# Scans ahead of the adding of sums, and one-pass gates for remote groups 1 to 4

## The chip, the cores and the metric

One Trainium2 chip, eight cores, one program on each, every core with its own tokens and no exchange between them. The metric is the device time of the slowest core in microseconds (us). TensorE is the matmul engine, VectorE, ScalarE and GpSimd work on tiles, SyncE (SP) issues most DMAs. Each engine runs its instructions in order and waits on semaphores.

## The reference, cut to what matters

One encoder layer on a prompt of 512 and a sample of 2048 tokens of width 1024. The part in question is the gated linear attention:

```python
x = layer_norm(x, ln_in_g, ln_in_b)
gq, gk, gv, gg, glr, nq, nk, nv = split(x @ w_in)
la = log_sigmoid(lr @ w_gate + b_gate) / 16       # lr: 16 columns per direction of glr
b = cumsum(la)                                    # along the tokens of a chunk
o = causal(q*exp(b) @ (k*exp(-b)).T) @ v + q*exp(b) @ state
state = exp(b_last) * state + (k*exp(b_last - b)).T @ v
```

It runs in both directions. Behind it come neighbourhood attention, the output projection, a layer norm, a gated convolutional MLP and a last layer norm.

## The kernel before, in words

Six cores share the sample and two the prompt: each owns 342 tokens (344 with its edges). A core that starts in the middle of a sequence needs the state that all tokens outside its own bring in. It computes this state itself from 15 tiles of 114 remote tokens, taken as NG = 5 groups of three tiles. It never projects their values: it sums (decayed key) times (normalised token) over the group, `kx`, and multiplies the sum by the value weights once at the end. The order on each engine is written out by hand, one function per engine, with semaphores between them.

For a group g the steps are: normalise its tiles (`measure_x` and `level_x` on VectorE, `root_x` and `scale_x` on ScalarE, `centre_x` and `shift_x` on GpSimd); transpose them on TensorE (`turn`), and write the transposed tile out of PSUM as a rounded high part (`turn_hi`, ScalarE) and a low part (`turn_lo`, VectorE); project to the 16 low-rank columns (`remote_low_rank`, 16 matmuls); copy that out of PSUM (`copy_low_rank`, ScalarE); multiply by the gate weights (`gate`, one per pair p of heads); soften (log-sigmoid by absolute value, exponential and logarithm: `soften_part`, `end_soften`, ScalarE); scan along the tokens (VectorE, line 1073); project the keys (24 matmuls per pair, `three_pass`); multiply keys by decay (line 1091, `kd`), transpose the product (line 1497), split it into high (line 742, ScalarE) and low (`kd_lo`, line 1098, VectorE); and sum `kx` (36 matmuls of 512 columns in three passes). `add_sums(g, p)` on VectorE adds pair p's half of the group's sums into an area in SBUF that is kept per direction.

A product in float32r takes one pass and rounds its operands; the kernel splits an operand in a high and a low part and takes three passes where it needs more. The gate is an exception: its operands are plain float32 (33 rows: 32 low-rank rows and one row that masks the tokens that don't count).

The groups overlap. TensorE's loop body for g turns the three tiles of group g + 1 between the key projections of g, then runs the low rank of g + 1 between the two transposes of `kd`, and the two gates of g + 1 inside the `kx` matmuls of g. The second and third tiles are turned into the banks that held the `kx` sums of group g - 1: `turn` waits at line 1378 for `kx_read`, which `add_sums` counts up. VectorE's body for g is: scan, late tiles (windows, `NORMED_LATE`), `add_sums(g - 1, 1)`, `turn_lo` of the next tiles with the two `kd` products, two `kd_lo`, three `measure_x` with two `level_x` (`NORMED_IN`), `add_sums(g, 0)`.

After group 4 come seven window tiles (the core's own tokens and their neighbourhood, tiles 15 to 21, "windows 0 to 6"), turned between and behind the last `kx` matmuls, then the low rank of the own tokens (line 1529) and the own query and key units (line 1537, four units of 24 matmuls, unit 1 behind window 6's turn, unit 2 behind the low part of all windows). On VectorE the sums are meanwhile multiplied by the layer norm's gain (`gain_sums`, two operations on two SBUF tensors each) and get its shift (`shift_sums`, also two each), while GpSimd makes the low parts of the weights (`split_lo`, line 432) after ScalarE's high parts (line 425).

## Time and profile before

| | us |
|---|---|
| median of 3 runs | 716.11 (715.64 to 717.07) |
| profiled execution, own time | 716.13 |
| its span on the slowest core (core 1) | 714.0 |
| TensorE busy in the span | 669.5 (94%) |
| VectorE, GpSimd, ScalarE busy | 353.4, 350.4, 334.1 |
| chain of waits, by engine | PE 82%, DVE 8%, ACT 4%, issue 4%, DMA 1% |

PE is TensorE, DVE VectorE, ACT ScalarE, POOL GpSimd. The chain follows the work that ended last back from the end. The remote stage is the first 137 us, its end and the start of the own tokens' work reach to about 173 us. A busy engine in a row of the timeline is shown with the start of the row, its length, and in brackets the idle time before it.

### The profile page before, as it was taken

What the parts mean: (1) busy time and instruction counts of PE and PEld (TensorE: products, weight loads), DVE (VectorE), ACT (ScalarE), POOL (GpSimd) and SP (SyncE); (2) the same over time, 40 slices, a digit from 0 to 9 for tenths busy, and PEclk for the clock granted to TensorE, in tenths of its full rate; (3) what the DMA queues carried; (4) which work ended last, traced back from release to release, by engine and by line L of the source; (5) the groups of instructions that cost most, each with busy time, mean ns of one, the idle gap of its engine ahead of it and who ended that gap; (6) DMA issues with size and microseconds to landing.
All of it is one profiled execution on the core that took longest, in us unless ns stands there. A gap on an engine that the chain in (4) does not pass through costs nothing.

```text
span 714.0 us, 9909 instructions; the slowest of 8 cores (710.1 to 714.0 us)
## 1 busy us (share of the span) xinstructions
PE 669.5 (94%) x3906; PEld 570.7 (80%) x3906; DVE 353.4 (49%) x573; ACT 334.1 (47%) x607; POOL 350.4 (49%) x163
## 2 busy tenths in 40 slices
PE   3999999989999999998989996999999999999995
PEld 2778877868878998775656775999999999877763
DVE  5777895693219200015883238366666666400018
ACT  3757767634262522137775232545555455422210
POOL 1356697747234634212004150477777777755640
PEclk9999999999999999996999998899999999999998
DMA  8943200523422213213741401444344443434302
GB/s 227 246 152 79 78 1 2 168 88 114 143 90 90 88 60 118 88 48 99 228 136 59 140 30 58 149 148 148 126 147 141 143 150 121 142 126 143 119 31 79
DMA packets 25264, 81.13 MB, mean 114 GB/s; under 512 B 3469, under 2 KB 4190, under 8 KB 25218
## 3 DMA queue, kind: packets, MB, share of 16 engines
q1 hardware_dynamic: 24886, 80.21, 35.5%
q8 instruction: 31, 0.51, 0.3%
q10 hardware_dynamic: 332, 0.29, 0.2%
q14 instruction: 15, 0.12, 0.1%
HBM read 76.27 MB, written 2.81 MB: 111 GB/s over the span
## 4 chain that ended last, share of the span: by engine, by line
PE 82%; DVE 8%; ACT 4%; issue 4%; DMA 1%; POOLq 0%; POOL 0%; DVEq 0%; SPq 0%; ACTq 0%
PE ps L110 24%; PE ps L112 23%; PE ps L111 23%; PE ps L1390 2%; DVE stats L973 2%; PE ps L1399 1%; PE ps L1400 1%; ACT big L864 1%; PE ps L1716 1%; PE ps L1649 1%; ACT big L873 1%; PE ps L1424 1%; PE ps L1721 1%; DMA big<-in_x_remote 1%; ACT big L882 1%
## 5 line engine op out<-in xcount | busy, mean ns | idle before, releaser
L432 POOL TENSOR_TENSOR w_split<-w_raw,w_split 128x1024 fp32r<-128x1024 f32 x94 | 229.8, 2449 | 193.6 <-ACT w_split L425 193.6
L425 ACT ACTIVATE w_split<-w_raw 128x1024 fp32r<-128x1024 f32 x94 | 99.1, 1054 | 108.0 <-PE ps L112 105.1
L110 PE MATMUL ps<-mid_r,w_split 128*128 128x344 f32 x352 | 113.7, 323 | 2.8 <-DVE mid_r L1341 2.8
L111 PE MATMUL ps<-mid_r,w_split 128*128 128x344 f32 x352 | 113.2, 322 | 0.0
L112 PE MATMUL ps<-mid_r,w_split 128*128 128x344 f32 x352 | 113.1, 321 | 0.0
L110 PE MATMUL ps<-w_split,big_r 128*128 128x512 f32 (+2 forms) x260 | 103.5, 398 | 2.1 <-POOL w_split L432 1.6
L112 PE MATMUL ps<-w_split,big_r 128*128 128x512 f32 (+2 forms) x260 | 102.4, 394 | 0.0
L111 PE MATMUL ps<-w_split,big_r 128*128 128x512 f32 (+2 forms) x260 | 102.3, 393 | 0.0
L110 PEld LDWEIGHTS ps<-mid_r,w_split 128*128 128x128 f32 x352 | 67.0, 190 | 3.1 <-DVE mid_r L1341 3.1
L111 PEld LDWEIGHTS ps<-mid_r,w_split 128*128 128x128 f32 x352 | 67.0, 190 | 0.0
L112 PEld LDWEIGHTS ps<-mid_r,w_split 128*128 128x128 f32 x352 | 67.0, 190 | 0.0
L110 PEld LDWEIGHTS ps<-w_split,big_r 128*128 128x128 f32 (+2 forms) x260 | 46.1, 177 | 16.7 <-POOL w_split L432 2.0
L112 PEld LDWEIGHTS ps<-w_split,big_r 128*128 128x128 f32 (+2 forms) x260 | 46.0, 177 | 14.4
L111 PEld LDWEIGHTS ps<-w_split,big_r 128*128 128x128 f32 (+2 forms) x260 | 46.1, 177 | 13.6
L1348 DVE SCALAR_TENSOR_TENSOR qk_area<-ps,conv,qk_area 128x342 f32<-128x342 f32 x44 | 25.2, 574 | 63.8 <-ACT qk_area L944 63.8
L1362 DVE TENSOR_TENSOR qk_area<-qk_area 128x342 f32<-128x342 f32 x22 | 54.4, 2471 | 2.4 <-DVE qk_area L1350 0.4
L1294 DVE SCALAR_TENSOR_TENSOR kx_area<-kx_area,ps 128x512 f32<-128x512 f32 (+1 forms) x12 | 8.2, 680 | 86.9 <-PE ps L112 86.7
L112 PE MATMUL ps<-big_r,w_split 128*128 128x344 f32 (+2 forms) x140 | 47.6, 340 | 0.0
L110 PE MATMUL ps<-big_r,w_split 128*128 128x344 f32 (+1 forms) x128 | 42.9, 335 | 0.0
L111 PE MATMUL ps<-big_r,w_split 128*128 128x344 f32 (+1 forms) x128 | 42.9, 335 | 0.0
L1178 DVE COPY mid<-ps 128x512 f32<-128x512 f32 x3 | 1.9, 683 | 80.9 <-PE ps L112 80.9
L432 POOL TENSOR_TENSOR mid_r<-w_raw,mid_r 128x1024 fp32r<-128x1024 f32 x5 | 11.7, 2354 | 60.5 <-ACT mid_r L425 60.5
(212 smaller groups left out, 1308.0 us busy)
## 6 DMA issues: line engine op xcount, KB each, us to landing
w_raw<-in_w_units SPq DMA_DIRECT2D x100, 512.0 KB, 3.3
big<-in_bias SPq DMA_DIRECT2D x24, 304.0 KB, 3.7
big<-in_x_remote SPq DMA_DIRECT2D x9, 448.0 KB
w_split_x<-in_x_window SPq DMA_DIRECT2D x6, 512.0 KB, 12.3
vg_area<-in_x_remote SPq DMA_DIRECT2D x6, 448.0 KB
qk_area<-vg_area SPq DMA_DIRECT2D x4, 344.0 KB, 5.2
gains<-in_ln_g SPq DMA_DIRECT2D x2, 512.0 KB, 5.8
gains<-in_ln_b SPq DMA_DIRECT2D x2, 512.0 KB, 7.0
```

The costliest lines, as they stand in the source:

```text
L110: pe.matmul(out, lh, rh, start=first, stop=False)
L111: pe.matmul(out, lh, rl, start=False, stop=False)
L112: return pe.matmul(out, ll, rh, start=False, stop=last)
L425: act.activation(w_of(n)[0], raw_of(n), ACT.Copy).then_inc(w_hi, 1)
L432: pool.tensor_tensor(lo, raw_of(n), hi.bitcast(F32), ALU.subtract).then_inc(w_lo, 1)
L864: act.activation(p_of, p_of, ACT.Exp, bias=nmax[0:rows, i:i + 1], scale=-1.0, accum_out=psum_p[0:rows, i:i + 1]).then_inc(p_done, 1)
L873: act.activation(pt[:, n % 4, 0:4, 0:rows], ps[:, 4 + n % 2, :].rearrange("p (k q) -> p k q", k=4)[:, :, 0:rows], ACT.Copy).then_inc(pt_ac ...
L973: dve.bn_stats(stats[0:rows, L % SRING, half, :], tile[:, half * HALF:(half + 1) * HALF]).then_inc(stat_done, 1)
L1294: dve.scalar_tensor_tensor(x1[0:rows, t, cols], x1[0:rows, t, cols], ALPHA, ps[0:rows, banks[t][half], :], ALU.mult, ALU.add).then_inc(add ...
L1348: dve.scalar_tensor_tensor(to, ps[:, j % 8, 0:OWN], conv[:, fc, part, 0:1], to, ALU.mult, ALU.add).then_inc(tap_prev, 1)
L1362: dve.tensor_tensor(prod[:, fc % 2, :], taps[:, 2 * fc % 4, :], taps[:, (2 * fc + 1) % 4, :], ALU.mult).then_inc(prod_done, 1)
L1390: mm = pe.transpose(ps[:, turn_bank(T) + half, k * rows:(k + 1) * rows], x_tile[T][0:rows, kc * P:(kc + 1) * P], ident[0:rows, 0:rows])
```

## The change

For groups 1 to 4 the gate becomes one float32r matmul over 97 stacked rows. The low rank's rounded high rows stand twice (rows 0 to 31 and 64 to 95) and its low rows once (32 to 63); the weights hold the rounded gate weights in rows 0 to 63, their low part in rows 64 to 95, and the masking row is row 96. Group 0 keeps the plain float32 gate with its own small table. The weights for groups 1 to 4 are loaded by SP behind tile 4, copied to float32r once by ScalarE, and their low part is made once by GpSimd. The scan of group g + 1 stands on VectorE ahead of `add_sums(g, 0)`, which moves to the head of the next loop body; `end_soften` stands ahead of the third `root_x`; and behind the loop the low parts of windows 3 and 4 stand ahead of `gain_sums(0)`. Some semaphores are merged.

```diff
-            sp.dma_start(outside[0], row[:, 0:(NG - 1) * GRP]).then_inc(rows_in, 16)
-            sp.dma_start(outside[1], row[:, (NG - 1) * GRP:]).then_inc(rows_in, 16)
-            for T in range(3, XPLACES):
+            sp.dma_start(outside[0], row[:, 0:GRP]).then_inc(rows_in, 16)
+            for T in range(3, 5):
                 load_x(T)
+            sp.dma_start(outside[1], row[:, GRP:]).then_inc(wg_in, 16)
+            sp.dma_start(wg_raw[0:3 * LR_ROWS], a["wg_sel"][0:3 * LR_ROWS, 1:NG]).then_inc(wg_in, 16)
+            sp.dma_start(wg_raw[OUT_ROW], a["wg_sel"][OUT_ROW, 1:NG]).then_inc(wg_in, 16)
+            sp.dma_start(wg_low, a["wg_sel"][0:LR_ROWS, 1:NG]).then_inc(wg_in, 16)
+            for T in range(5, XPLACES):
+                load_x(T)
...
             split_lo(pool, 1)
-            pool.wait_ge(first_gains_in, 32)
+            pool.wait_ge(w_lo, 2)
+            pool.wait_ge(lr_hi, 2)
+            pool.tensor_tensor(wg_sel[LAST], wg_low, wg_sel[LAST].bitcast(F32), ALU.subtract).then_inc(lr_lo, 1)
+            pool.wait_ge(lr_lo, 2)
+            pool.wait_ge(gains_in, 32)
...
             def copy_low_rank(g):
                 act.wait_ge(lr_ready, g + 1)
-                act.activation(lr_r[g][0:2 * LOWRANK, :], ps[0:2 * LOWRANK, LR_BANK, 0:GRP], ACT.Copy).then_inc(lr_read, 1)
+                act.activation(lr_r[g][0:LR_ROWS, :], ps[0:LR_ROWS, LR_BANK, 0:GRP], ACT.Copy).then_inc(lr_read, 1)
+                if g:
+                    act.wait_ge(lr_read, 2 * g)
+                    act.activation(lr_r[g][LAST, :], lr_r[g][0:LR_ROWS, :].bitcast(F32), ACT.Copy).then_inc(lr_read, 1)
...
-            act.dma_start(wg_sel, a["wg_sel"]).then_inc(sel_in, 16)
+            act.dma_start(wg_first, a["wg_sel"][2 * LR_ROWS:3 * LR_ROWS + 1, 0]).then_inc(sel_in, 16)
...
             end_soften(0)
+            act.wait_ge(wg_in, 16 * 4)
+            act.activation(wg_sel[0:3 * LR_ROWS + 1], wg_raw[0:3 * LR_ROWS + 1], ACT.Copy).then_inc(lr_hi, 1)
+            act.activation(outside_r, outside[1], ACT.Copy).then_inc(lr_hi, 1)
...
                     soften_part(g + 1, 1)
+                    end_soften(g + 1)
                     for T in NORMED_IN[g][2:3]:
                         root_x(T)
-                    end_soften(g + 1)
...
+            def scan_gates(g):
+                dve.wait_ge(soft_step, 6 * (g + 1))
...
+            def low_rank_lo(g):
+                dve.wait_ge(lr_read, 2 * g)
+                dve.tensor_tensor(lr_r[g][LOW], ps[0:LR_ROWS, LR_BANK, 0:GRP], lr_r[g][0:LR_ROWS].bitcast(F32),
+                                  ALU.subtract).then_inc(lr_rest, 1)
...
             for g in range(NG):
                 tiles = next_tiles(g)
...
+                if g == 0:
+                    scan_gates(g)
                 else:
+                    add_sums(g - 1, 0)
...
                 for p in range(NPAIR):
+                    if p and g < NG - 1:
+                        low_rank_lo(g + 1)
                     dve.wait_ge(kd_hi, NPAIR * g + p + 1)
...
-                if g == NG - 1:
-                    turn_lo(WINDOWS[2])
-                add_sums(g, 0)
+                if g < NG - 1:
+                    scan_gates(g + 1)
+            turn_lo(WINDOWS[2])
+            add_sums(NG - 1, 0)
...
+            turn_lo(WINDOWS[3])
+            turn_lo(WINDOWS[4])
             gain_sums(0)
...
-            turn_lo(WINDOWS[3])
-            turn_lo(WINDOWS[4])
             shift_sums(0)
...
             def gate(g, p):
-                pe.wait_ge(lr_read, g + 1)
+                pe.wait_ge(lr_read, 2 * g + 1)
+                need(pe, lr_rest, g)
+                if g:
+                    pe.wait_ge(lr_lo, 2)
                 need(pe, kd_lo, NPAIR * (g - 1) + p + 1)
-                pe.matmul(ps[:, z_bank(g, p), 0:GRP], wg_sel[:, g, p * P:(p + 1) * P], lr_r[g],
+                cols = slice(p * P, (p + 1) * P)
+                w = wg_sel[0:3 * LR_ROWS + 1, g - 1, cols] if g else wg_first[:, cols]
+                pe.matmul(ps[:, z_bank(g, p), 0:GRP], w, lr_r[g],
                           start=True, stop=True).then_inc(z_ready, 1)
```

`scan_gates(g)` holds the two scans of lines 1067 to 1074 as they were.

## Rows read from the trace of the kernel before

**Rows 1.** Timeline of PE, group 1 (start, length, engine, line, operation, tiles, count).
```profile
63.64 0.33 PE L1399 MATMUL ps<-big_r,mid_r 128*32 128x342 f32 x1
63.80 0.32 PE L1400 MATMUL ps<-big_r,mid_r 128*32 128x342 f32 x1
...
66.93 0.84 PE L1424 MATMUL ps<-qk_area 33*128 33x342 f32 x2
67.70 0.50 PE L110 MATMUL ps<-w_raw_r,mid_r 114*128 114x512 f32 x1
68.04 0.39 PE L111 MATMUL ps<-vg_area_r,mid_r 114*128 114x512 f32 x1
```
**Rows 2.** Timeline of PE, turns and first key matmuls, groups 1 to 3.
```profile
57.66 1.72 PE L1390 MATMUL ps<-ident,big 114*128 114x114 f32 x16
...
82.36 0.97 PE L1390 MATMUL ps<-ident,big 114*128 114x114 f32 x8 [0.39 <-issue]
...
102.33 0.42 PE L110 MATMUL ps<-big_r,mid_r 128*128 128x342 f32 x1 [0.98 <-DVE mid L1073]
...
108.36 0.97 PE L1390 MATMUL ps<-ident,vg_area 114*128 114x114 f32 x8 [1.21 <-issue]
```
**Rows 3.** Timeline of DVE, groups 0 to 2.
```profile
55.48 2.46 DVE L1025 TENSOR_SCALAR kx_area<-ps,early 128x1024 f32<-128x1024 f32 x2
...
66.86 0.56 DVE L1098 TENSOR_TENSOR w_split<-ps,mid_r 114x384 fp32r<-114x384 f32 x1 [2.19 <-ACT mid_r L742]
...
72.96 2.47 DVE L1027 SCALAR_TENSOR_TENSOR kx_area<-ps,early,kx_area 128x1024 f32<-128x1024 f32 x2
...
79.83 2.43 DVE L1027 SCALAR_TENSOR_TENSOR kx_area<-ps,early,kx_area 128x1024 f32<-128x1024 f32 x2
```
**Rows 4.** Timeline of ACT, group 1, from the low-rank copy to softening.
```profile
66.01 0.45 ACT L644 ACTIVATE qk_area<-ps 32x342 f32<-32x342 f32 x1 [1.46 <-PE ps L1400]
66.36 0.47 ACT L742 ACTIVATE mid_r<-ps 114x384 fp32r<-114x384 f32 x1
...
71.15 0.51 ACT L657 ACTIVATE ps<-ps,bg_neg 128x342 f32<-128x342 f32 x1
...
72.84 0.77 ACT L663 ACTIVATE mid<-mid 128x684 f32<-128x684 f32 x1
```
**Rows 5.** Timelines of ACT, DVE, PE and POOL, group 0; last, one wide ACT copy.
```profile
37.53 1.00 ACT L640 ACTIVATE big_r<-ps 128x456 fp32r<-128x456 f32 x2 [0.42 <-PE ps L1390]
...
38.12 1.17 DVE L1006 TENSOR_TENSOR big_r<-ps,big_r 128x456 fp32r<-128x456 f32 x2 [0.24 <-ACT big_r L640]
...
39.87 0.40 PE L1399 MATMUL ps<-big_r,mid_r 128*32 128x342 f32 x1
...
35.27 7.12 POOL L569 TENSOR_TENSOR big_r<-big,w_raw_r 114x1024 fp32r<-114x1024 f32 x3 [9.37 <-PE ps L1390]
...
208.80 1.36 ACT L803 ACTIVATE kx_area<-kx_area 128x1376 f32<-128x1376 f32 x1
```
**Rows 6.** Timelines of DVE, POOL and ACT, after the last group.
```profile
145.32 4.57 DVE L1116 TENSOR_TENSOR kx_area<-kx_area,gains 128x1024 f32<-128x1024 f32 x2
...
145.36 3.44 POOL L432 TENSOR_TENSOR w_split<-w_raw,w_split 128x1024 fp32r<-128x1024 f32 x1 [0.56 <-ACT w_split L425]
153.83 3.47 POOL L432 TENSOR_TENSOR w_split<-w_raw,w_split 128x1024 fp32r<-128x1024 f32 x1 [5.02 <-ACT w_split L425]
...
146.22 1.09 ACT L640 ACTIVATE big_r<-ps 128x512 fp32r<-128x512 f32 x2 [0.94 <-PE ps L1390]
```
**Rows 7.** Timeline of PE, window 5's turn and the first own unit.
```profile
151.00 1.17 PE L1390 MATMUL ps<-ident,w_split_x 128*128 128x128 f32 x8 [2.28 <-DVE big_r L1006]
...
156.80 0.32 PE L110 MATMUL ps<-big_r,w_split 128*128 128x344 f32 x1
```
**Rows 8.** Busy time by stretches: length, PE, PEld, DVE, ACT, POOL, granted clock, DMA share, GB/s.
```profile
4.00:6.00 2.00, 0.00 (x0) 0.00 (x0) 0.00 (x0) 0.00 (x0) 0.00 (x0) 1.00 0.96 243
...
152.00:156.00 4.00, 3.47 (x15) 2.58 (x13) 4.00 (x6) 1.75 (x3) 2.17 (x1) 0.62 0.00 0
```

More of the change, by code:

```diff
@@ L139, in encoder @@
         kx_area = sb("kx_area", [P, 4640])
-        qk_area = sb("qk_area", [P, 2 * GLA_H * M])
+        with ExitStack() as sooner:
+            qk_area = sooner.enter_context(nc.sbuf_tensor("qk_area", [P, 2 * GLA_H * M], F32))
+        qk_area_r = sb("qk_area_r", [P, 2 * GLA_H * M], F32R)
         with ExitStack() as sooner:
@@ L206, in encoder @@
                   split[:, WT // 2, 1, 0:GT * NPAIR * P].rearrange("p (t n) -> p t n", t=GT)]
[L207 to L212 removed]
+        LR_ROWS = 2 * LOWRANK
+        LOW, LAST = slice(LR_ROWS, 2 * LR_ROWS), slice(2 * LR_ROWS, 3 * LR_ROWS)
+        OUT_ROW = slice(3 * LR_ROWS, 3 * LR_ROWS + 1)
+        wg_raw = cut(qk_area, 0, NG - 1, NPAIR * P)
+        wg_sel = cut(qk_area_r, 0, NG - 1, NPAIR * P)
+        wg_first = kx_area[0:LR_ROWS + 1, (NG - 1) * NPAIR * P:NG * NPAIR * P]
+        at = (NG - 1) * NPAIR * P
+        lr_r = [qk_area[0:LR_ROWS + 1, at:at + GRP]]
+        lr_r += [qk_area_r[0:3 * LR_ROWS + 1, at + g * GRP:at + (g + 1) * GRP] for g in range(1, NG)]
+        outside = [qk_area[LR_ROWS:LR_ROWS + 1, at:at + GRP], qk_area[OUT_ROW, at + GRP:at + NG * GRP]]
+        outside_r = qk_area_r[OUT_ROW, at + GRP:at + NG * GRP]
+        assert at + NG * GRP <= 2 * GLA_H * M
         kx = cut(kx_area, 0, 2, NPAIR * D)
@@ L1012, in split_x_lo @@
                 dve.tensor_tensor(x_lo[T][0:GR, :], x, x_hi[T][0:GR, :].bitcast(F32), ALU.subtract).then_inc(x_split_lo, 1)
+            def scan_gates(g):
+                dve.wait_ge(soft_step, 6 * (g + 1))
+                if g:
+                    dve.wait_ge(carried, g)
+                else:
+                    dve.wait_ge(set_done, 3)
+                for p in range(NPAIR):
+                    dve.tensor_tensor_scan(er[:, p, 1:GRP + 1], ps[:, z_bank(g, p), 0:GRP], er[:, p, 1:GRP + 1], er[:, p, 0:1],
+                                           ALU.add, ALU.add).then_inc(scanned, 1)
+            def low_rank_lo(g):
+                dve.wait_ge(lr_read, 2 * g)
+                dve.tensor_tensor(lr_r[g][LOW], ps[0:LR_ROWS, LR_BANK, 0:GRP], lr_r[g][0:LR_ROWS].bitcast(F32),
+                                  ALU.subtract).then_inc(lr_rest, 1)
             def add_sums(g, p):
@@ L1066, in _ @@
                 tiles = next_tiles(g)
-                dve.wait_ge(soft_step, 6 * (g + 1))
-                if g:
-                    dve.wait_ge(carried, g)
-                else:
-                    dve.wait_ge(set_done, 3)
-                for p in range(NPAIR):
-                    dve.tensor_tensor_scan(er[:, p, 1:GRP + 1], ps[:, z_bank(g, p), 0:GRP], er[:, p, 1:GRP + 1], er[:, p, 0:1],
-                                           ALU.add, ALU.add).then_inc(scanned, 1)
+                if g == 0:
+                    scan_gates(g)
+                else:
+                    add_sums(g - 1, 0)
                 for T in NORMED_LATE[g - 1] if g else ():
@@ L1946, in layouts @@
         places = bias_places(core)
-        gates_of = np.stack([np.concatenate([gates[d], gates[d], np.full((1, NPAIR * P), MASKED, np.float32)]) for d in side],
+        gates_of = np.stack([np.concatenate([gates[d]] * 6 + [np.full((1, NPAIR * P), MASKED, np.float32)]) for d in side],
                             axis=1)
```

35 lines of the change are left out of this document (16 added, 19 removed).

## The prediction

> **What bounds the kernel now.** I read the chain of waits first (82% TensorE), then the timelines of each engine over the remote stage (30 to 137 us) and its end (137 to 173 us), because the change touches only these. In the remote stage each of five groups passes through the same loop, and the question is which engine closes it.
>
> TensorE nearly fills groups 0 and 1. It then idles 0.39 us in group 2 and 0.98 + 1.21 us in group 3 [rows 2]. The first of these, and by its place the third, ends when VectorE has added the second half of the previous group's sums: `turn` of a group's third tile needs `kx_read`. VectorE's side of group 2 has no gap [rows 3]: from the second `kd_lo` at 66.86 it measures three tiles and levels two, adds the first half (72.96), scans, measures two late tiles and adds the second half, ending at 79.83 + 2.43 = 82.26; the turn starts at 82.36. From that turn to the next low-rank copy TensorE works without a gap (turn, 24 key matmuls, transposes, 16 low-rank matmuls, about 7.6 us). So in groups 2 and 3 the loop is: low-rank copy, `kd` split, VectorE's unbroken row, turn, keys, low rank. TensorE has little room there, but is not what is late. In group 1 the sums end at 55.48 + 2.46 = 57.94 and the third tile's turn, the second half of the 16 transposes from 57.66, starts at 58.44: 0.5 us of slack [rows 2, 3].
>
> **The gates.** Low-rank matmuls of the same 342 columns follow each other at 63.80 - 63.64 = 0.16 us. A gate starts at 66.93 and the next matmul at 67.70, whose own successor comes 0.34 us later, 0.1 more than between the 512-column matmuls that follow (0.23) [rows 1]: 0.87 in all, a little more with the change into it. No row has a one-pass gate of 97 rows; bounds are 0.16 (the low-rank matmul) and 0.95 (as now). I take 0.2, nearest to the low-rank row, a saving of 0.75 each, 1.5 us a group, 6.0 over four groups. It reaches the end only where TensorE is what is late.
>
> **What the gates now wait for.** After the low-rank copy (0.45 us) ScalarE makes a second copy of the same width, which waits for the first, ahead of the second `kd` copy. Today that copy starts 0.35 us after the low-rank copy [rows 4]; now it waits 0.45 + 0.03, then 0.37 more: 0.5 us later. Behind it on VectorE stands the second `kd_lo`, and behind that the whole row above. VectorE's own low part (0.56 us at most, as the `kd_lo` of rows 3 is wider) falls into its 2.19 us wait there, free; without that cover it would cost 0.5. The first gate waits for it: copy end 0.45 + 0.55 us after the low rank, against 0.7 + 0.33 us of matmuls in between, a stall of about 0.1.
>
> **Scans before sums.** The row keeps its length, only its order changes, so the second half of the sums ends no earlier. In group 2 VectorE reaches 72.96 free; the scan needs the end of softening. With the third root put behind it, softening ends at 71.15 + 0.51 + twice 0.77 (exponential and logarithm of 684 columns) = 73.2, and with the waits between them 73.3 [rows 4], so VectorE now idles 0.35 us where it had the sums to do. The early scan does remove the 0.98 us wait for keys, but TensorE then stands at the turn of the third tile instead. The periods become: group 1, whose slack was 0.5, +0.5 + 0.35 - 0.5 = +0.35; group 2, +0.85; group 3, where VectorE is later (TensorE's idles are larger) and softening has more time, +0.5. Together +1.7, with idles of roughly 1.9, 2.7 and 3.8 us before the third turn. Bounds: 0 (the copy hidden) and +2.6 (0.85 three times).
>
> **Group 0.** The two new copies on ScalarE stand between the softening and the turning of tile 3. Between 0.77 us for 684 columns [rows 4] and 1.36 for 1376 [rows 5] the first (1024) costs 1.0, the second (1368, one row) 1.35; together 2.25 after overlap. ScalarE had 0.42 us idle before tile 5's copy, and VectorE's low part ended at 39.29, 0.58 before the low rank at 39.87 [rows 5]. 2.25 - 0.42 - 0.58 is 1.25; I take +1.0, since tile 5 itself is turned a little later anyway. Bounds 0 and 2.25. GpSimd's extra subtraction (2.4 us, as its three, 7.12 in all) fits into the 9.37 us it waits [rows 5]; its waits for gains and copies delay the three by under 2 us, and the last is wanted at 45.
>
> **Loads.** SP issues four loads, some 0.53 MB, ahead of tiles 5 to 8 (one earlier load goes). At 243 GB/s [rows 8] that is 2.2 us for tiles not measured before 28 us: hidden; if not, up to 2.2. ScalarE's queue loads 132 KB less while the first tile lands, at most 0.54 us at that rate; I take -0.3 of 0 to -0.54.
>
> The Trainium skill, "DMA: Bandwidth & Descriptors", section "Queues, rings and completion order", says each DMA engine takes turns between the queues with work. By that rule the table shares the first tile's time and the whole 0.54 would come off; no run here shows that split yet, and the sum would be 0.24 lower.
>
> **Group 3's sums and the end.** After the last low rank TensorE has no turn of a third tile to wait for and is what is late; the two gates give back 1.5 - 0.1 = -1.4.
>
> At the end, TensorE stands 2.28 us before window 5's turn until 151.00 [rows 7], as VectorE makes the window low parts behind `gain_sums`. With two of them ahead, the turn comes at 148.7, the own low rank at 149.6 and, at the full clock (16 matmuls of 0.16), its end at 152.1; now the first own unit starts at 156.80 [rows 7]. Units of 24 matmuls take 3.8 us and window 6's turn 0.7, so the third unit would be ready at 160.4 instead of 165.1. But it needs window 6's low part, VectorE's late. Operations of VectorE on two SBUF tensors shut out GpSimd and are shut out by it: the pair of `gain_sums` begun at 145.32 took 4.57 us and the split begun at 145.36 beside it 3.44 [rows 6]. With the split's usual 2.4 (the three of rows 5) that is first gain 1.15, split until 148.8, second gain: one after the other. Followed from 145.3: windows 3 and 4 until 148.0 (ScalarE gives window 4 at 147.31), gains 150.4, sides 150.8, first shift 152.1. The split that follows window 5's turn by 2.83 us (153.83 after 151.00) is ready at 151.5 and goes between the two shifts: 154.5, second shift 155.7, window 5 157.0, sums 159.4. Now the next splits, ready after window 6's turn at 155.9, stand ahead of each gain: 160.5, gain 161.7, split 164.1, gain 165.3, window 6 at 166.0. So the third unit starts at 166.0, **+0.9** against 165.1, after an idle of 5.2 us. Bounds: -4.7 (no meeting with GpSimd) and +0.9.
>
> **The clock.** After the 2.28 us idle and a further short one, the granted clock averaged 0.62 in 152 to 156 [rows 8]: part of the stretch at 1.2 GHz instead of 2.4, 4 x 0.38 = 1.5 us lost. The 1.21 us idle left it at full. I charge 1.5 us for the idle of 3.8 us in group 3 and 1.5 for that of 5.2, nothing for 1.9 and 2.7. Bounds 0 and 4.5.
>
> The Trainium skill, "TensorE: Matmul & The Clock Gate", section "HAM oscillation — how this bites in real kernels", has the clock fall again at each wait in a broken matmul stream. Were group 2's idle to count too, the sum would be 1.5 higher.
>
> **Sum** on the profiled execution's own 716.13 us (span 714.0 and 2.1 around it; the median of the runs is 716.11): -0.3 + 1.0 + 1.7 - 1.4 + 0.9 + 3.0 = +4.9, **721.0 us**.
>
> **Rivals.** *The end runs clear.* If the two-tensor operations do not meet GpSimd's splits, the third unit starts 4.7 us sooner, the end decides, and the idle with its 1.5 goes: -0.3 + 1.0 + 1.7 + 1.5 - 1.4 - 4.7 = -2.2, 713.9 (712.4 at the full clock in group 3). For it: the stall of 2.28 and the slow low rank do go. Against it: the times of turn and split are tied to each other, so the meeting is no accident. It decides once VectorE begins the second of the first shifts before GpSimd's split is ready, 0.6 us sooner than followed. *The stalls leave the clock alone*: 721.0 - 3.0 = 718.0, and with one meeting less (2.4) 715.6. For it: the stalls are single ones. *TensorE is the bound all along.* Then the groups give 1.5 each instead of costing: -0.3 + 1.0 - 6.0 + 0.9 + 1.5 = -2.9, 713.2. Against it the idles of rows 2, each ended by VectorE. *The gates are no cheaper*: 1.4 more, 722.4.
>
> **Chances.** Forecast 0.46, clear end 0.19, clock untouched 0.22, TensorE bound 0.07, gates no cheaper 0.06. About 0.2% (1.4 us) can be told from no change. Slower: 0.46 + 0.06 + half of 0.22 less a little, 0.62; faster: 0.19 + 0.07 less a little, 0.24; same 0.14. The range reaches from the clear end (713.0) to the forecast with a third drop of the clock and 1.0 more in group 0 (723.6). The likeliest case alone spans 718.5 to 723.6.
>
> **What would show it.** Right: second `kd` copies 0.5 us further behind the low-rank copy; scans right behind softening with VectorE idle before them; no wait for `scanned`, but idles of 2 us or more before each third tile's turn; low clock after group 3's; the own low rank at full clock; a long idle before the third own unit, ended by window 6's low part, beside slow `gain_sums`. Wrong: TensorE without gaps through groups 1 to 3, or gates of 0.7 us, or window 6's low part done before TensorE asks for it.

## The result: slower by 0.9%, and where the time went

The changed kernel takes 724.0 us (median of four runs, 721.66 to 725.06) against 716.6; the ratio is 1.0094 [1.0078, 1.0110], 6.7 us slower by the ratio and 7.4 by the medians. The forecast was 721.0 with a range of 713.0 to 723.6; the ratio gives 722.9, and the median by itself lies 0.4 above the range. Medians and ratios leave out executions in which the cores of one die ran at a lower granted clock than those of the other; f4 below had no others, so only cores 4 to 7 are read there. The changed kernel's profiled execution took 724.48 us, its span on core 0 is 722.4. The page gives less TensorE and no new busy engine; the chain of waits has lost TensorE and gained ScalarE and "issue":

```profile
PE 666.1 (92%) x3898; PEld 573.9 (79%) x3898; DVE 359.2 (50%) x577; ACT 338.9 (47%) x613; POOL 351.3 (49%) x164
...
PE 77%; DVE 9%; ACT 7%; issue 5%; DMA 1%; POOLq 0%; POOL 0%; DVEq 0%; SPq 0%; ACTq 0%
```

A loop whose stages overlap is best compared by one mark per turn. I took the start of ScalarE's low-rank copy of each group, and at the end the first low part that VectorE makes of the turned sums. The differences, as means over the eight cores (a core's start varies by 2 us, the differences hardly), show each stage by itself. Group 0 is from group 0's copy to group 1's, and so on:

| us | group 0 | group 1 | group 2 | group 3 | group 4 and end | sum |
|---|---|---|---|---|---|---|
| before | 17.8 | 23.4 | 24.0 | 26.0 | 62.4 | 153.6 |
| after | 19.3 | 23.6 | 25.8 | 28.3 | 64.1 | 161.0 |

The stages differ by 7.4 us, the start of the first copy by -0.4 (24.4 and 23.9), so the last mark stands 7.0 later; behind it both run alike (534.4 and 534.7 to the end). Each stage in the trace of after:

**Gates.** They are as cheap as forecast. On the timeline of PE (start, length, engine, line, operation, tiles, count) the first takes until 45.87, 0.24 us, against 0.87 for the plain one [rows 1]; the next matmul behind the second starts 0.16 after it.

```profile
45.63 0.39 PE L1468 MATMUL ps<-qk_area_r 97*128 97x342 f32 x1
45.87 0.40 PE L110 MATMUL ps<-w_raw_r,mid_r 114*128 114x512 f32 x1
...
47.26 0.32 PE L1468 MATMUL ps<-qk_area_r 97*128 97x342 f32 x1
```

**Group 0.** ScalarE's two copies last 1.04 and 1.35 us, VectorE waits 2.14 behind them, and the low rank starts at 41.84, with a wait of 1.49 that it did not have [rows 5]:

```profile
32.10 1.04 ACT L714 ACTIVATE qk_area_r<-qk_area 97x1024 fp32r<-97x1024 f32 x1
33.16 1.35 ACT L715 ACTIVATE qk_area_r<-qk_area 1x1368 fp32r<-1x1368 f32 x1
...
36.12 0.81 DVE L1021 TENSOR_SCALAR vg_area<-vg_area,agg,rstd 114x1024 f32<-114x1024 f32 x1 [2.14 <-ACT rstd L629]
...
41.84 0.34 PE L1437 MATMUL ps<-big_r,mid_r 128*32 128x342 f32 x1 [1.49 <-DVE big_r L1030]
```

**Groups 1 to 3.** The second key copy (L766) starts 0.99 behind the low-rank copy instead of 0.35 [rows 4], and the second `kd_lo` (L1135) waits for it:

```profile
68.15 0.45 ACT L662 ACTIVATE qk_area_r<-ps 32x342 fp32r<-32x342 f32 x1 [1.48 <-PE ps L1438]
68.63 0.49 ACT L665 ACTIVATE qk_area_r<-qk_area_r 32x342 fp32r<-32x342 f32 x1
69.14 0.49 ACT L766 ACTIVATE mid_r<-ps 114x384 fp32r<-114x384 f32 x1
...
69.67 0.56 DVE L1135 TENSOR_TENSOR w_split<-ps,mid_r 114x384 fp32r<-114x384 f32 x1 [0.53 <-ACT mid_r L766]
```

All that TensorE saves, and more, it then spends in front of the third tile's turn, which had 0.39 and 1.21 us there, and none in group 1 [rows 2]:

```profile
60.55 0.97 PE L1428 MATMUL ps<-ident,big 114*128 114x114 f32 x8 [1.33 <-issue]
...
85.52 0.97 PE L1428 MATMUL ps<-ident,big 114*128 114x114 f32 x8 [2.69 <-issue]
...
103.85 0.42 PE L110 MATMUL ps<-big_r,mid_r 128*128 128x342 f32 x1 [0.58 <-DVE mid L1045]
...
112.27 1.75 PE L1428 MATMUL ps<-ident,vg_area 114*128 114x114 f32 x8 [3.62 <-issue]
```

**The clock** falls behind these idles. Busy time by stretches, core 0 (columns as in [rows 8]; the granted clock stands third from the end) gives 0.96, 0.50 and 0.69 of full, so 4 x (0.04 + 0.50 + 0.31) = 3.4 us of TensorE's time are lost by running at 1.2 GHz instead of 2.4 for part of these stretches:

```profile
108.00:112.00 4.00, 0.65 (x7) 0.44 (x5) 3.93 (x7) 3.11 (x7) 3.40 (x2) 0.96 0.00 0
112.00:116.00 4.00, 3.73 (x16) 3.76 (x17) 3.88 (x8) 2.43 (x5) 0.37 (x1) 0.50 0.00 0
116.00:120.00 4.00, 4.00 (x22) 3.98 (x20) 0.09 (x1) 1.74 (x3) 4.00 (x2) 0.69 0.00 0
```

The same view of all cores shows that group 2's idle is a toss-up: 2.69 to 2.72 us everywhere, but behind it cores 1, 2, 3 and 6 drop and cores 0, 4, 5 and 7 don't.

```profile
core 1: us, PE busy (x) PEld busy (x) DVE busy (x) ACT busy (x) POOL busy (x), PEclk, DMA share, GB/s
84.00:88.00 4.00, 3.52 (x16) 3.55 (x17) 4.00 (x8) 2.55 (x7) 0.50 (x2) 0.60 0.00 0
...
core 4: us, PE busy (x) PEld busy (x) DVE busy (x) ACT busy (x) POOL busy (x), PEclk, DMA share, GB/s
84.00:88.00 4.00, 4.00 (x29) 4.00 (x30) 3.52 (x7) 3.29 (x8) 1.40 (x1) 1.00 0.00 0
```

**The end.** The wait ahead of window 5's turn is gone and the own low rank runs at full clock from 154.80. But now the third own unit starts at 170.82 after 4.66 us of nothing. VectorE's second pair of gain operations takes 5.67 us beside three splits of GpSimd's that take 8.98, and window 6's low part stands behind it:

```profile
162.00 2.46 DVE L1066 SCALAR_TENSOR_TENSOR kx_area<-ps,early,kx_area 128x1024 f32<-128x1024 f32 x2
164.50 5.67 DVE L1154 TENSOR_TENSOR kx_area<-kx_area,gains 128x1024 f32<-128x1024 f32 x2
170.09 0.67 DVE L1030 TENSOR_TENSOR big_r<-ps,big_r 128x224 fp32r<-128x224 f32 x2
...
163.40 8.98 POOL L441 TENSOR_TENSOR w_split<-w_raw,w_split 128x1024 fp32r<-128x1024 f32 x3 [3.60 <-ACT w_split L434]
...
170.82 0.65 PE L110 MATMUL ps<-big_r,w_split 128*128 128x344 f32 x1 [4.66 <-DVE big_r L1030]
```

The clock falls once more (0.71, 0.50 and 0.93 in the stretches from 168 to 180). Both engines are slow where they overlap: a pair of gains alone takes 2.35 (at 153.51, while GpSimd stood idle), and a split alone 2.4. The Trainium skill, "SBUF — State Buffer", section "Who interferes with whom", says that the port pair which VectorE and GpSimd share is an exclusive lock, and that a VectorE instruction with two SBUF inputs contends with a GpSimd instruction that reads SBUF; the trace agrees, with 5.67 for 2.35 and 8.98 for three times 2.4.

### The profile page after: what moved, and what is told of

It reads as the page before. It is cut to its first block, busy times and chain, and to the rows that moved or that the text cites. A ratio compares the mean times of both kernels' runs of the same rounds, so it can differ in the third digit from the quotient of the medians.

```text
span 722.4 us, 9917 instructions; the slowest of 8 cores (717.3 to 722.4 us)
## 1 busy us (share of the span) xinstructions
PE 666.1 (92%) x3898; PEld 573.9 (79%) x3898; DVE 359.2 (50%) x577; ACT 338.9 (47%) x613; POOL 351.3 (49%) x164
## 4 chain that ended last, share of the span: by engine, by line
PE 77%; DVE 9%; ACT 7%; issue 5%; DMA 1%; POOLq 0%; POOL 0%; DVEq 0%; SPq 0%; ACTq 0%
PE ps L110 23%; PE ps L112 22%; PE ps L111 22%; PE ps L1428 2%; DVE stats L997 2%; ACT big L888 1%; PE ps L1760 1%; PE ps L1437 1%; PE ps L1438 1%; ACT big L897 1%; ACT big L906 1%; PE ps L1765 1%; DVE big_r L1030 1%; DVE kx_area L1358 1%; DMA big<-in_x_remote 1%
## 5 line engine op out<-in xcount | busy, mean ns | idle before, releaser
L110 PEld LDWEIGHTS ps<-mid_r,w_split 128*128 128x128 f32 x352 | 67.9, 193 | 3.1 <-DVE mid_r L1379 3.1
L111 PEld LDWEIGHTS ps<-mid_r,w_split 128*128 128x128 f32 x352 | 67.9, 193 | 0.0
L112 PEld LDWEIGHTS ps<-mid_r,w_split 128*128 128x128 f32 x352 | 67.8, 193 | 0.0
L112 PEld LDWEIGHTS ps<-w_split,big_r 128*128 128x128 f32 (+2 forms) x260 | 46.0, 177 | 14.3
L110 PE MATMUL ps<-big_r,w_split 128*128 128x344 f32 (+1 forms) x128 | 44.2, 346 | 4.8 <-DVE big_r L1030 4.8
L111 PE MATMUL ps<-big_r,w_split 128*128 128x344 f32 (+1 forms) x128 | 43.9, 343 | 0.0
L441 POOL TENSOR_TENSOR mid_r<-w_raw,mid_r 128x1024 fp32r<-128x1024 f32 x5 | 11.7, 2358 | 59.5 <-ACT mid_r L434 59.5
```

Of the source, the lines that this page charges most:

```text
L110: pe.matmul(out, lh, rh, start=first, stop=False)
L111: pe.matmul(out, lh, rl, start=False, stop=False)
L112: return pe.matmul(out, ll, rh, start=False, stop=last)
L441: pool.tensor_tensor(lo, raw_of(n), hi.bitcast(F32), ALU.subtract).then_inc(w_lo, 1)
```

## The experiments

The theory: VectorE's unbroken row closes the loop in groups 1 to 3, so TensorE's saving turns into idle, the idle costs clock, and each cost has its own place. The rivals: TensorE is the bound; the stacked gates alone, or the new order alone, are the loss; the clock's loss is absorbed. Each kernel was timed beside the kernel before on the same chip. On the chip of the first four the kernel before took 729.35 us (behind the last mark 546 to 547 instead of 533 to 535), so ratios are compared, not times. A difference of two ratios carries both intervals, by my estimate 1.6 to 1.9 us in all, and those of e5, e7 and e8 rest on three executions each; so small differences are read from the stage table, means over the cores:

| | group 0 | 1 | 2 | 3 | 4, end | ratio to before [95%] |
|---|---|---|---|---|---|---|
| before | 17.8 | 23.4 | 24.0 | 26.0 | 62.4 | 1 |
| after | 19.3 | 23.6 | 25.8 | 28.3 | 64.1 | 1.0094 [1.0078, 1.0110] |
| e1 gates alone | 19.4 | 23.2 | 24.7 | 26.8 | 61.4 | 1.0026 [1.0010, 1.0041] |
| e2 orders alone | 17.9 | 23.4 | 24.3 | 27.2 | 65.2 | 1.0052 [1.0032, 1.0072] |
| e3 end undone | 19.4 | 23.6 | 26.5 | 27.1 | 62.0 | 1.0076 [1.0055, 1.0097] |
| e4 window 6 ahead | 19.4 | 23.6 | 26.3 | 27.4 | 57.1 | 0.9995 [0.9978, 1.0013] |
| e5 late tiles in gaps | 19.4 | 22.8 | 22.8 | 24.8 | 59.9 | 0.9919 [0.9904, 0.9933] |
| e6 busy stall | 19.5 | 23.6 | 25.0 | 26.7 | 57.1 | 0.9968 [0.9955, 0.9981] |
| e7 copy behind | 19.6 | 23.1 | 26.0 | 25.9 | 56.9 | 0.9945 [0.9927, 0.9963] |
| e8 copies moved | 17.7 | 23.6 | 26.0 | 27.4 | 57.1 | 0.9967 [0.9953, 0.9981] |
| f1 all three | 17.8 | 22.3 | 22.3 | 24.8 | 60.3 | 0.9889 [0.9873, 0.9906] |
| f2 finer orders | 17.8 | 22.0 | 22.1 | 25.5 | 62.4 | 0.9929 [0.9916, 0.9942] |
| f3 plain gates | 17.8 | 23.6 | 23.4 | 23.7 | 62.6 | 0.9957 [0.9944, 0.9970] |

**The gates alone, and the orders alone.** e1 takes the orders of the change back:

```diff
-                if g == 0:
-                    scan_gates(g)
-                else:
-                    add_sums(g - 1, 0)
+                scan_gates(g)
...
-                if g < NG - 1:
-                    scan_gates(g + 1)
...
+                add_sums(g, 0)
```

(and the end of softening and the low parts of windows 3 and 4 to their old places); e2 is the kernel before with these three orders and its plain gates.

> Only the one-pass gates of the change, with the scans, the softening and the window low parts in their old places. Theory (VectorE's row closes the loop; the gates' saving reaches the end in group 4 alone): group 0 keeps its +1.5 us for ScalarE's two copies, groups 1 to 3 pay up to 0.6 each for the second low-rank copy, group 4 gives back 1.3, and no idle is long enough to lower the clock: +1 to +2 against the kernel before, 718 us. Rival (TensorE is the bound): each of four groups gives 1.5 back, 1.5 - 6.0 = -4.5, 712 us. Second rival (the stacked gates are the whole loss): 724 us as the changed kernel.

> Only the orders of the change (scans ahead of the sums, end of softening ahead of the third root, low parts of windows 3 and 4 ahead of the gain), with the plain float32 gates. Theory: no cost in group 0, VectorE's row about 0.64 us less late than in the changed kernel and TensorE 1.5 busier in each group, so the idles before the third turn shrink to about 0, 0.7 and 1.6 us and the clock stays up until the end; groups 2 and 3 cost 0.4 and 1.1, the end 0.25 and about 2.6 for its idle and clock: +4.4, 721 us. Rival (order is harmless, the gates are the loss): no difference from the kernel before, 716.6 us.

Measured 1.0026 (+1.9 us) and 1.0052 (+3.7): both near the theory's +1 to +2 and +4.4, far from either rival. The two halves add up to about the whole (+5.6 of +6.7), so neither is the culprit alone. Both expectations were wrong on the clock, which in these groups was to stay up: in e1 it fell on all eight cores behind the wait of 3 us in group 3 (core 0: 0.68 and 0.90 in the two stretches of 4 us from 104), in e2 on all eight behind 2.0 to 2.1 us before the third turn (core 0: 0.57 from 108 to 112), and took 1.7 us from TensorE each time. That the times came out near is partly luck. In e1 TensorE's saving ends in a wait for VectorE's scan, in e2 the idles before the third turn are 0.75 and 2.08 (0.7 and 1.6 expected). Timeline of PE, e1:

```profile
77.69 0.42 PE L110 MATMUL ps<-big_r,mid_r 128*128 128x342 f32 x1 [0.88 <-DVE mid L1045]
83.72 0.97 PE L1424 MATMUL ps<-ident,big 114*128 114x114 f32 x8 [1.21 <-issue]
...
104.42 0.42 PE L110 MATMUL ps<-big_r,mid_r 128*128 128x342 f32 x1 [2.98 <-DVE mid L1045]
```

and e2:

```profile
81.96 0.97 PE L1397 MATMUL ps<-ident,big 114*128 114x114 f32 x8 [0.75 <-issue]
...
107.62 1.28 PE L1397 MATMUL ps<-ident,vg_area 114*128 114x114 f32 x8 [2.08 <-issue]
...
166.14 0.65 PE L110 MATMUL ps<-big_r,w_split 128*128 128x344 f32 x1 [4.64 <-DVE big_r L1006]
```

In group 2 the kernel before waited 0.39 in all [rows 2]; e1, with the gates some 1.4 us cheaper, waits 0.88 + 1.21 there, and its period is 0.7 longer. A saving on an engine that is not late is a longer wait.

**The end.** e3 puts the low parts of windows 3 and 4 back; e4 leaves them and moves one more:

```diff
-            gain_sums(1)
             turn_lo(WINDOWS[6])
+            gain_sums(1)
```

> The changed kernel with the low parts of windows 3 and 4 back behind the gain and the sides. Theory: the third own unit's idle of 4.7 us goes, a 2.3 us idle before window 5's turn with a slow own low rank returns: 2.7 to 2.9 faster than the changed kernel, 721 us. Rival (the end costs nothing, the clock drop there is made up later): 724 us, the same as the changed kernel; second rival (the early low parts are a gain of their own and hide a loss elsewhere): slower than the changed kernel, 726 us.

> The changed kernel with window 6's low part ahead of the second pair of gain operations. Theory (the 4.7 us idle of the third own unit is VectorE standing in a gain of 5.7 us beside GpSimd's splits, and the clock falls behind that idle): the low part is made at about 165.1 on the clock of the slowest core, the third unit starts at 166.0 without an idle, and the clock stays up: 4.7 + 1.7 to 3.4 faster than the changed kernel, 716.5 to 718 us. Rival (the meeting of VectorE and GpSimd only moves to the next operation and the sums are then late for the values): at most 1 us faster, 723 us.

e3: 1.0076, 1.3 us faster than after by the ratios, which is within their intervals and alone does not rule out the first rival, and 2.0 in the last stage of the table, which speaks against both; the 2.7 to 2.9 expected was too much. e4: 0.9995, 7.1 us faster than after by the ratios and 6.9 in that stage. So the change's idea for the end was half done: the low parts of windows 3 and 4 ahead of the gains only pay when window 6's goes too. Window 6's alone, with windows 3 and 4 in their old place, was not run, so how much of the 6.9 needs all three is open. Timelines of DVE and PE, e4: the low part at 161.32 ahead of the slow gains, and no idle but the 0.15 of the second unit.

```profile
158.94 2.46 DVE L1066 SCALAR_TENSOR_TENSOR kx_area<-ps,early,kx_area 128x1024 f32<-128x1024 f32 x2
161.32 0.67 DVE L1030 TENSOR_TENSOR big_r<-ps,big_r 128x224 fp32r<-128x224 f32 x2
161.91 5.26 DVE L1154 TENSOR_TENSOR kx_area<-kx_area,gains 128x1024 f32<-128x1024 f32 x2
...
159.07 0.43 PE L110 MATMUL ps<-big_r,w_split 128*128 128x344 f32 x1 [0.15 <-DVE big_r L1030]
```

The lock is still there (5.26, then 6.75 for the shifts); nobody late waits for it any more. The rival, that the meeting only moves on and costs the same, falls. From here on e4 is the base.

**The clock by itself.** e6 lets TensorE work where it would stand:

```diff
+                            if g > 1 and T == tiles[2]:
+                                pe.wait_ge(scanned, NPAIR * g + 2)
+                                for n in range((14, 20)[g - 2]):
+                                    pe.matmul(ps[:, PAIR_BANK[1], 0:GRP], w_of(0)[0][:, 0:P], xt[:, 0, 0, :], start=True, stop=True)
                             turn(T)
```

> The run with window 6 ahead, and in groups 2 and 3 TensorE does 14 and 20 matmuls of 342 columns (2.2 and 3.2 us, into a bank that nobody reads) where it would stand idle before the third turn; it does no useful work more or less. Theory (the idle lets the clock fall to 1.2 GHz behind it, and TensorE has no slack there): the granted clock stays 1.00 from 84 to 124 us on every core and 1.7 to 3.4 us come back: ratio 0.995 to 0.997. Rival (the clock's loss is taken up by VectorE, which is what is late): same time as the run with window 6 ahead, ratio 0.999 to 1.000.

0.9968, 1.9 us below e4 (1.8 by the stage table, 1.7 to 3.4 expected), and the granted clock is 1.00 on every core from 80 to 132 us; core 1, where after had 0.60 and 0.57:

```profile
84.00:88.00 4.00, 3.52 (x26) 3.28 (x25) 4.00 (x8) 2.82 (x7) 0.92 (x2) 1.00 0.00 0
112.00:116.00 4.00, 4.00 (x29) 4.00 (x28) 3.12 (x6) 3.68 (x8) 1.79 (x1) 1.00 0.01 4
```

So the clock's loss is a cost of its own, and the idle is its cause: matmuls without use, in place of an idle, make the kernel faster. The run also gives the periods without that loss, 23.6, 25.0 and 26.7, the same within 0.05 us on all cores.

**The second copy, and the table's copies.** e7 puts ScalarE's second low-rank copy behind the second key copy, and the first gate one product later:

```diff
-                if g:
-                    act.wait_ge(lr_read, 2 * g)
-                    act.activation(lr_r[g][LAST, :], lr_r[g][0:LR_ROWS, :].bitcast(F32), ACT.Copy).then_inc(lr_read, 1)
...
                                    ACT.Copy).then_inc(kd_hi, 1)
+                if g < NG - 1:
+                    copy_again(g + 1)
...
-                            if g < NG - 1 and p == 0 and (half, t) in ((0, 1), (1, 0)):
+                            if g < NG - 1 and p == 0 and (half, t) in ((0, 2), (1, 0)):
```

(`copy_again` holds the lines taken out.) e8 moves the two table copies:

```diff
+            act.wait_ge(wg_in, 16 * 4)
+            act.activation(wg_sel[0:3 * LR_ROWS + 1], wg_raw[0:3 * LR_ROWS + 1], ACT.Copy).then_inc(lr_hi, 1)
+            act.activation(outside_r, outside[1], ACT.Copy).then_inc(lr_hi, 1)
             for p in range(NPAIR):
                 soften_part(0, p)
             end_soften(0)
-            act.wait_ge(wg_in, 16 * 4)
...
```

> The run with window 6 ahead, and ScalarE's second low-rank copy stands behind the second key copy instead of ahead of it; the first gate stands one three-pass product later on TensorE. Theory (the copy delays the second kd_lo and with it VectorE's whole row by 0.5): three periods shorter by 0.5 each, and the idles before the third turn 0.5 shorter, so that fewer cores lose their clock in group 2: 1.5 to 3 faster, ratio 0.995 to 0.9975. Rival (the delay is hidden in VectorE's other waits): same, ratio 0.999 to 1.000.

> The run with window 6 ahead, and ScalarE's two copies of the gate table stand ahead of the first softening, where ScalarE waits about 2 us for group 0's gates, instead of behind it. Theory (they delay tile 3's turning and all behind it): group 0 from one low-rank copy to the next 1.3 to 1.5 us shorter (17.8 instead of 19.3), the rest as it was: ratio 0.9975. Rival (the table has not landed by then): ScalarE waits for it and group 0 is longer than now, ratio above 1.000; second rival (other things in group 0 are as late): under 0.5 us.

e7: 0.9945, 3.6 us below e4, above the 1.5 to 3 expected; the stage table shows 2.3 (0.5 in group 1, 1.7 in groups 2 and 3 together, as the clock's falls shift between them), and the rest is within the two intervals. e8: 0.9967, 2.0 below e4 (also by the stage table), with 17.7 us in group 0, which is the time of before: the whole cost of group 0 was these two copies, and ScalarE's wait for the first gates hides them. e8 also shows that not each fall of the clock costs time: on its cores 2 and 6 the clock fell in group 2 alone, which took 1.7 us from TensorE, and groups 2 and 3 together lasted 51.7 us, as in e6 without a fall; on cores 0, 4 and 5 it fell in group 3 alone, for 3.4, and they lasted 54.4 to 54.5. So the rival that the clock's loss is absorbed is wrong for the whole (e6) but right for such a fall.

**VectorE's row.** e5 takes the late window tiles out of the row (their roots on ScalarE move behind them; not printed):

```diff
-                for T in NORMED_LATE[g - 1] if g else ():
-                    measure_x(T)
                 if g:
                     add_sums(g - 1, 1)
...
+                    for T in NORMED_LATE[g - 1][:1] if g and p else ():
+                        measure_x(T)
                     dve.wait_ge(keys_ready, NPAIR * g + p + 1)
...
+                    for T in NORMED_LATE[g - 1][1:] if g and p else ():
+                        measure_x(T)
                     if p and g < NG - 1:
                         low_rank_lo(g + 1)
```

> The run with window 6 ahead, and on VectorE the late window tiles no longer between the two halves of the sums but in VectorE's own waits (the first ahead of the second key product, the second ahead of the low-rank low part), their roots on ScalarE moved behind accordingly. Theory (VectorE's unbroken row is what is late in groups 1 to 3, and its end is what the third tile's turn waits for): the idles of 1.3, 2.7 and 3.6 us before the third turn shrink by 1.4, 2.9 and 2.9 us, the clock stays up, TensorE becomes the bound and the cheap gates pay: from one low-rank copy to the next some 22 to 23.5 us, three periods 68 to 71 instead of 77.6: 6 to 9 faster than the run with window 6 ahead, ratio to the kernel before 0.987 to 0.991. Rival (GpSimd's or ScalarE's later window work is the next to be late): at most 3 faster, ratio 0.995 or more.

0.9919, 5.4 us below e4 (4.1 by the stage table; 6 to 9 expected). In the remote stage it does what was expected: the idles before the third turn go in groups 1 and 2, 0.65 is left in group 3, and the periods are 22.8, 22.8 and 24.8, 70.3 in all (68 to 71 expected). The shortfall stands elsewhere: the end is 2.7 longer on the mean. Window 6, the late tile of group 4, was moved with the others, ScalarE now roots and scales it just ahead of writing out the turned window 0, and the last group's first `kx` product starts after 2.07 us instead of 0.95 (timeline of PE, e5; the first two rows are what is left in group 3). That lengthens the end by 2.2 to 2.4 us on six cores, and by 4.0 on cores 4 and 7, where the clock fell behind this wait (core 4: 0.57 from 136 to 140).

```profile
105.22 0.97 PE L1430 MATMUL ps<-ident,vg_area 114*128 114x114 f32 x8 [0.65 <-issue]
...
115.71 0.40 PE L1470 MATMUL ps<-qk_area_r 97*128 97x342 f32 x1 [0.88 <-issue]
...
135.96 0.47 PE L110 MATMUL ps<-big_r,mid_r 114*128 114x512 f32 x1 [2.07 <-issue]
```

The clock was to stay up, and did not everywhere. On cores 1, 5 and 6 it fell in group 3 behind waits of 0.8 and 0.9 us, which the other cores had too; from 92 to 96, core 1 and core 0:

```profile
92.00:96.00 4.00, 4.00 (x13) 3.18 (x12) 3.93 (x8) 3.80 (x10) 3.90 (x2) 0.58 0.01 4
92.00:96.00 4.00, 4.00 (x19) 3.28 (x18) 3.93 (x8) 3.81 (x10) 3.84 (x3) 1.00 0.02 4
```

This took 1.7 us from TensorE and cost next to nothing: group 3 lasted 24.8 on these three cores and 24.7 to 24.8 on the others, whose TensorE stood the 0.65 instead.

**Together.** f1 joins e4, e5, e7 and e8. f2 also measures the second late tile ahead of the first `kd_lo`, has ScalarE root and scale the first late tile behind the first key copy, and window 6 behind both sums of keys. f3 is the kernel before with f2's orders and plain gates.

> Window 6 ahead, late tiles in VectorE's waits as in that run, the second low-rank copy behind the second key copy, the table copies ahead of the first softening: four edits on the changed kernel. Theory (the costs stand in different places and add, but with TensorE the bound in groups 1 to 3 the second copy's 0.5 no longer counts in full): the late-tile run's 0.9919 less 2 us for the copies and 0.5 to 1 for the second copy: ratio 0.988, 708 us. Rival (they all free the same stretch): no better than the best of the single ones, 0.992.

> As the run with all three, but the second late tile is measured ahead of the first kd_lo (not ahead of the low-rank low part), and ScalarE roots and scales the first late tile behind the first key copy and sums both keys behind the second. Theory (in the late-tile run TensorE still stands 0.8 us before the first kx product and 0.9 before the first gate of each group, behind these two): both idles go, periods of 21.2 to 22.5 us instead of 22.8, 22.8 and 24.8, 3 to 5 faster than with all three: ratio 0.982 to 0.985, 703.5 to 705.5 us. Rival (GpSimd's 20 us of work a group is the next bound): under 1 us faster than with all three.

> The kernel before with its plain float32 gates, no new table, copies or low parts, but with every order of the best version. Theory (the cheap gates pay only where TensorE is late, which it now is): group 0 as before, periods of 23.4 us, the end 4.7 shorter than before: 7 to 8 faster than before, ratio 0.989 to 0.990, so that the gates are worth 3.5 to 5 us to the best version. Rival (VectorE, ScalarE or GpSimd close the loop still): ratio within 0.002 of the best version.

f1: 0.9889 (0.988 expected), about 708 us. Its end of 60.3 is 59.5 on four cores and 61.1 on the four whose clock fell in it. f2 and f3 miss by 0.6 to 1.1%. Their periods in groups 1 and 2 come as expected (22.0 and 22.1; 23.6 and 23.4), f2's group 3 does not (25.5), and their ends are 62.4 and 62.6, some 5 us longer than in e4. In f2's group 3 VectorE levels a tile in 2.90 us, which alone takes 0.8, beside a GpSimd product begun 0.04 us before; the scan behind it is late, TensorE stands 1.9 to 2.0 for it on all cores, and on six the clock falls. Timelines of POOL, DVE and PE, f2:

```profile
89.55 2.40 POOL L555 TENSOR_TENSOR w_split_x<-w_split_x,gains 128x1024 f32<-128x1024 f32 x1
...
89.59 2.90 DVE L1024 TENSOR_SCALAR vg_area<-vg_area,agg,rstd 114x1024 f32<-114x1024 f32 x1 [0.71 <-ACT rstd L629]
...
96.18 0.43 PE L110 MATMUL ps<-big_r,mid_r 128*128 128x342 f32 x1 [1.98 <-DVE mid L1048]
```

For f2's end the trace points to this (no run tests it alone): window 6 is scaled at 132.77, GpSimd normalises it from 134.09, and only then starts the first three splits, which now run into the first pair of gains, 7.43 us. Window 5's low part comes at 150.97, and TensorE has stood 3.10 us; f3 shows the same (gains of 7.40, a wait of 3.07). Timelines of POOL, DVE and PE, f2:

```profile
134.09 2.39 POOL L555 TENSOR_TENSOR w_split_x<-w_split_x,gains 56x1024 f32<-56x1024 f32 x1 [3.54 <-ACT w_split_x L646]
...
138.93 8.15 POOL L441 TENSOR_TENSOR w_split<-w_raw,w_split 128x1024 fp32r<-128x1024 f32 x3
...
140.75 7.43 DVE L1159 TENSOR_TENSOR kx_area<-kx_area,gains 128x1024 f32<-128x1024 f32 x2
150.97 1.28 DVE L1033 TENSOR_TENSOR big_r<-ps,big_r 128x512 fp32r<-128x512 f32 x2
...
152.31 0.42 PE L110 MATMUL ps<-big_r,w_split 128*128 128x344 f32 x1 [3.10 <-DVE big_r L1033]
```

The value of the cheap gates can be read from the two: f2 is 2.0 us faster than f3 (0.9929 and 0.9957), 3.5 to 5 expected; 1.6 and 1.3 us come in groups 1 and 2 and 1.8 is lost again in group 3.

**The last window.** f4 is f1 with window 6 measured, rooted and scaled where the changed kernel does it (VectorE's new lines; ScalarE's are not printed).

```diff
+                for T in NORMED_LATE[g - 1] if g == NG - 1 else ():
+                    measure_x(T)
                 if g:
                     add_sums(g - 1, 1)
```

> The run with all three, but window 6 (the one late tile of group 4) is measured, rooted and scaled where the changed kernel does it; only the late tiles of groups 1 to 3 stand in VectorE's waits. Theory (in the runs with late tiles moved, ScalarE roots and scales window 6 ahead of turning window 0, so that the last group's first kx product starts after an idle of 2.8 instead of 0.95 us; the stretch behind the last low-rank copy is 60.3 us on average instead of 57.1): that stretch falls to 57.1, the rest stays: 3.2 faster than with all three, ratio 0.984 to 0.985, 705 us. Rival (the longer end comes from GpSimd's backlog of the earlier windows): under 1 us faster, ratio 0.988.

There is no ratio; I compare cores 4 to 7. The last stage is 57.8 us there (57.1 expected; 60.3 in f1), with the 0.95 back ahead of the `kx` product and no fall of the clock, so the theory of window 6 holds:

```profile
130.56 0.47 PE L110 MATMUL ps<-big_r,mid_r 114*128 114x512 f32 x1 [0.95 <-issue]
```

Over the whole program the longest span of the four cores is 704.9 (median of 11 runs), and 713.7 with the kernel before: -8.8. For f1 on its chip the same four cores give 705.2 and 713.3, -8.1. So of the 2.5 us gained in the end only some 0.7 shows at the end of the program; what takes the rest behind it is open. (In the two profiled executions these cores took 534.1 us behind the last mark with f4 and 533.1 with f1, and the clock took 11.1 to 14.3 us from TensorE there against 8.3 to 11.1; why is not known.) f1 is the fastest with a ratio, 1.1% below the kernel before.

## Why the prediction had the sign right and was 2 to 3 us short

By its own steps, measured from the stage table (mean over cores):

| step | predicted | measured | read from |
|---|---|---|---|
| startup | -0.3 | -0.4, within the spread | first low-rank copy, mean 24.4 to 23.9; by core 23.4 to 25.5 and 23.4 to 25.7 |
| group 0's copies | +1.0 | +1.5 | 17.8 to 19.3; e8 gives back 1.7 |
| groups 1 to 3, without clock | +0.35 +0.85 +0.5 = +1.7 | +0.24 +1.02 +0.75 = +2.0 | e6 against before |
| clock in the groups | +1.5 | +2.3 | after against e6: 0.8 in group 2, 1.5 in group 3 |
| gates of group 4 | -1.4 | -1.3 | its low-rank copy to its first `kx` product, 21.51 to 20.20, every core within 0.04 |
| end and its clock | +0.9 + 1.5 = +2.4 | +2.9 | rest of the last stage, which is 1.6 longer in all |
| sum | +4.9 | +7.0 (+6.7 by the ratio) | |

- *The mechanism held.* VectorE's row decides, shown by e5; the idles before the third turn were 1.33, 2.69 and 3.62 on core 0 (1.9, 2.7 and 3.8 forecast); the third own unit starts after an idle ended by window 6's low part (4.66, 5.2 forecast) beside slow gains; the own low rank runs at full clock; gates take 0.16 to 0.24 (0.2). Of the rivals, "TensorE is the bound" fell with e1, "the stalls leave the clock alone" with e6, "the end runs clear" with the row of 4.66, "gates no cheaper" with the rows of the gates.
- *Mis-sized: the clock.* "I charge 1.5 us for the idle of 3.8 us in group 3 and 1.5 for that of 5.2, nothing for 1.9 and 2.7." One fall takes 1.7 us from TensorE on core 4 (0.78 and 0.79 in two stretches of 4 us) and 3.4 on core 0, in group 3 as at the end (1.7 on three cores there, 3.4 on five), and the idle of 2.7 counted on four of the eight cores. The rule of the Trainium skill, "TensorE: Matmul & The Clock Gate", section "HAM oscillation — how this bites in real kernels", that was weighed there (the clock falls again at each wait in a broken stream) would have added 1.5 for group 2: four cores show that fall and four don't. It cost less than 1.5 where it came: groups 2 and 3 together lasted 51.7 us in e6, 53.1 on cores 4 and 5 of after (1.7 lost in group 3), 53.7 to 53.9 on cores 1, 2 and 3 (1.7 in each), 54.6 on cores 0 and 7 (3.4 in group 3) and 55.3 on core 6 (1.7 and 3.4), so 0.5 to 0.8 for group 2's fall.
- *Mis-sized: group 0.* I took +1.0 of a worked 1.25, "since tile 5 itself is turned a little later anyway"; tile 5 was not later (its turn starts 6.6 us behind the start of `end_soften`, before and after). Counted from there, the copies put ScalarE's turning of tile 3 back by 2.4 us (core 0 against core 1 before) and the low rank by 1.7, so only 0.7 of the 1.0 us of waits covered them; the delay went through VectorE's row (its 2.14 us wait).
- *Failed: "no wait for `scanned`".* 0.58 to 0.63 us of it stayed in group 3 on the four cores whose clock had not fallen before, where VectorE's levelling beside GpSimd took 2.85 to 2.88 us; on the other four it took 1.65 to 2.16. It is part of group 3's +0.75.
- *Not settled: the startup.* The first tile's landing varies by core (the first measuring starts at 5.0 to 6.9 us before, at 5.2 to 6.1 after) by far more than the 0.3 us, so neither the term nor what was weighed beside it, the rule of the Trainium skill, "DMA: Bandwidth & Descriptors", section "Queues, rings and completion order" (each DMA engine takes turns between the queues with work), can be read from these runs.
- *The window low parts.* "Third own unit starts 166.0 against 165.1": from the last group's first `kx` product it is 27.88 us (core 0) instead of 27.6 (core 1 before), +0.25 for +0.9. The 27.6 hold a fall of 1.7 ahead of that unit, which is gone; the rest of that step goes by its size to the falls behind the new idle, 2.8 on the mean.
- *The range.* Its lower end, 713.0, is none of the sums worked out (the clear end gives 713.9, or 712.4 at the full clock); its upper end comes to 723.5 by its own terms.

## What to carry to other kernels

Before an operation is made cheaper, find which engine's unbroken row closes the loop: here TensorE's saving of 1.5 us a group was worth nothing in groups 1 to 3 until the late tiles' statistics left VectorE's row, and then 1.3 to 1.6 of it in groups 1 and 2. Count every idle that a saving opens on TensorE by what the clock makes of it, on all cores, and ask whether TensorE is late behind it: where it is not, a fall can cost nothing. Where VectorE and GpSimd must share SBUF for a while, let what TensorE waits for go ahead of it: one line moved in that way (with two already ahead) was worth 7 us, as much as the whole change cost.
